# Adding up the squares of six chunks in fp32 on VectorE before the partition sum of an RMSNorm

**Profiler page.** One profiled execution on the slowest core, in us unless ns is written; L12 is line 12 of the kernel. 1 busy time (PEld: TensorE's weight loads), 2 busy tenths in 40 slices (PEclk: granted clock), 3 DMA queues, 4 the chain that ended last, 5 costly groups with the idle time before them and its releaser, 6 DMA issues.

```text
span 3169.5 us, 64607 instructions; the slowest of 8 cores (3147.7 to 3169.5 us)
## 1 busy us (share of the span) xinstructions
PE 3081.1 (97%) x25368; PEld 2343.7 (74%) x25368; DVE 1313.6 (41%) x2362; ACT 1240.2 (39%) x1826; POOL 459.3 (14%) x860
## 2 busy tenths in 40 slices
PE   4799999999999999999999999999999999999999
PEld 2577877778787787876767777777777778777767
DVE  2634525254362533525335252442625335252321
ACT  4524435154442534434253252533515344252420
POOL 1011111111111111111111111111111111111111
PEclk9899999999999999999999999999999999999999
DMA  8496968869697796978978678786877969778775
GB/s 164 79 147 99 161 109 132 134 110 159 98 143 125 126 149 101 155 119 159 154 132 145 110 131 136 114 134 99 146 121 122 138 96 151 111 126 140 129 131 107
DMA packets 153031, 407.54 MB, mean 129 GB/s; under 512 B 29472, under 2 KB 42912, under 8 KB 152736
## 3 DMA queue, kind: packets, MB, share of 16 engines
q0 software_dynamic: 127360, 378.59, 75.3%
q1 hardware_dynamic: 25376, 24.82, 2.8%
HBM read 768.73 MB, written 14.20 MB: 247 GB/s over the span
## 4 chain that ended last, share of the span: by engine, by line
PE 92%; DMA 4%; DVE 1%; ACT 1%; issue 1%; SPq 0%; DVEq 0%; ACTq 0%; POOLq 0%
PE ps L484 87%; PE ps L486 5%; DMA x<-xT 2%; DMA o_vp<-stg 1%; DMA x<-memT 1%; DMA yT<-x 1%; DVE mx L503 0%; DMA w<-WA 0%; ACT rs L493 0%; SPq L111 0%; ACT sq L560 0%; DVE xa L503 0%; ACT den L493 0%; DVE x L499 0%; DVE pb L499 0%
## 5 line engine op out<-in xcount | busy, mean ns | idle before, releaser
L484 PE MATMUL ps<-mx,w 128*128 128x288 bf16 x13312 | 1653.1, 286 | 9.4 <-DVE mx L503 6.0
L484 PEld LDWEIGHTS ps<-mx,w 128*128 128x128 bf16 x13312 | 1304.0, 98 | 343.4 <-issue 13.8
L493 ACT ACTIVATE rs<-ps 128x576 f32<-128x576 f32 (+1 forms) x552 | 354.6, 645 | 1224.1 <-PE ps L484 1214.7
L484 PE MATMUL ps<-act,w 128*128 128x288 bf16 (+1 forms) x5648 | 741.8, 287 | 0.0
L499 DVE TENSOR_TENSOR act<-ps,rs 128x576 bf16<-128x576 f32 x352 | 266.8, 758 | 1045.6 <-PE ps L484 1044.5
L484 PEld LDWEIGHTS ps<-act,w 128*128 128x128 bf16 x5648 | 537.2, 98 | 199.0 <-issue 66.2
L111 POOL DMA_DIRECT2D w<-WA x536 | 284.4, 531 | 1754.9 <-PE ps L484 1725.9
L484 PE MATMUL ps<-xa,w 128*128 128x288 bf16 x3328 | 454.3, 290 | 14.5 <-DVE xa L503 11.5
L484 PEld LDWEIGHTS ps<-xa,w 128*128 128x128 bf16 x3328 | 327.8, 99 | 107.1 <-issue 22.3
L499 DVE TENSOR_TENSOR x<-ps,x 128x288 f32<-128x288 f32 (+1 forms) x384 | 212.7, 554 | 238.5 <-PE ps L484 236.2
L560 ACT ACTIVATE sq<-x 128x1152 f32<-128x1152 f32 x128 | 147.3, 1160 | 335.4 <-DVE x L499 245.9
(11 more groups left out here) (95 smaller groups left out, 1242.4 us busy)
## 6 DMA issues: line engine op xcount, KB each, us to landing
w<-WA POOLq DMA_DIRECT2D x536, 512.0 KB, 7.8
w<-WD POOLq DMA_DIRECT2D x256, 352.0 KB, 5.2
x<-xT SPq DMA_DIRECT2D x32, 288.0 KB, 8.9
yT<-x SPq DMA_DIRECT2D x32, 288.0 KB, 6.6
mkcTs<-mkcT POOLq DMA_DIRECT2D x16, 128.0 KB, 8.2
mvcs<-mvc POOLq DMA_DIRECT2D x16, 128.0 KB, 8.8
x<-memT SPq DMA_DIRECT2D x4, 256.0 KB, 21.5
o_mk<-rs SPq DMA_DIRECT2D x8, 128.0 KB, 12.0
```

The costliest lines, as they stand in the source:

```text
L484: fn = lambda e: e.matmul(real(out), real(lhsT), real(rhs), start=first, stop=last)
L493: fn = lambda e: e.activation(out=real(out), in_=real(in_), func=func, scale=scale, bias=bias)
```

**Old kernel.**

- median of 3 runs: 3169.85 us (3167.96 to 3431.68)
- profiled execution, its own time: 3171.0 us
- its span, slowest core: 3169.5 us (cores 3147.7 to 3169.5)
- granted TensorE clock, mean of a core: 0.991 to 0.993
- busy: TensorE matmul / VectorE / ScalarE: 3081.1 (97%) / 1313.6 (41%) / 1240.2 us (39%)
- chain of work that ended last: PE 92%, DMA 4%, DVE 1%, ACT 1%, issue 1%

**Computes.**

```python
def rms_norm(x, g):
    xf = x.astype(jnp.float32)
    xf = xf * lax.rsqrt(jnp.mean(xf * xf, axis=-1, keepdims=True) + EPS)
    return xf.astype(x.dtype) * g

def layer(x, ...):                     # x: (B, L, 1024)
    u = rms_norm(x, attn_norm_g) @ w_in
    ...                                # window attention a, short conv cy, memory attention mo
    mix = concat([rms_norm(a, ..), rms_norm(cy, ..), rms_norm(mo, ..)])
    h = x + mix @ w_out
    gate, up = split(rms_norm(h, ffn_norm_g) @ w_gate_up, 2)
    return h + (silu(gate) * up) @ w_down, ...
```

**Modification.** In `xnorm` the squares of chunk pairs (0,1), (2,3) and (4,5) are added up in fp32 in the first `sq` tile by two VectorE additions over 2 x 576 elements. One more addition folds that tile's two halves into a bf16 `sqs` tile, and one pair of matmuls sums it over the partitions. The pair (6,7) goes its old way. A norm so has four matmuls in place of eight; its VectorE additions are two of 1152 elements and two of 576, in place of four of 576. The first square now waits for chunks 2 and 3 to be written instead of 4 and 5; the first matmuls wait for chunks 6 and 7 as before. The first `sq` tile stays taken until the fold.

```diff
--- before.py
+++ after.py
@@ -572,10 +572,21 @@
             return rs
 
         def xnorm(g, l, gj, dst, dkey):
-            u = V("U")
-            for i in range(4):
-                yield from square_sum(xc(g, 2 * i, 2), xk(g, 2 * i, 2 * i + 1), ones1024[:], "ones1024", u, i == 0, i == 3,
-                                      xk(g, 4, 5) if i == 0 else (), xk(g, 6, 7) if i == 0 else ())
+
+            u, p = V("U"), V("sq")
+            for i in range(3):
+                q = p if i == 0 else V("sq")
+                yield Op("act", [(lambda e, i=i, q=q: e.activation(out=sq[q.idx][:], in_=real(xc(g, 2 * i, 2)), func=AF.Square),
+                                xk(g, 2 * i, 2 * i + 1), [("sq", q)], True, 200 + 0.833 * 2 * T, None)],
+                       after=xk(g, 2, 3) if i == 0 else ())
+                if i:
+                    yield o_tt(lambda: sq[p.idx][:], lambda: sq[p.idx][:], lambda q=q: sq[q.idx][:], ALU.add, 2 * T,
+                               [("sq", p), ("sq", q)], [("sq", p)])
+            r = V("sqs")
+            yield o_tt(lambda: sqs[r.idx][:], lambda: sq[p.idx][:, 0, :], lambda: sq[p.idx][:, 1, :], ALU.add, T, [("sq", p)], [("sqs", r)])
+            yield o_pe([mm(ub(u, si, H), ones1024[:], lambda si=si: sqs[r.idx][:, H * si:H * si + H], True, False, [("sqs", r), "ones1024"],
+                           bk(u, si), H, si == 1) for si in range(2)], xk(g, 6, 7))
+            yield from square_sum(xc(g, 6, 2), xk(g, 6, 7), ones1024[:], "ones1024", u, False, True)
             rs = yield from rsqrt(u)
             for c in range(8):
                 yield o_stt(dst[:, c, :], xc(g, c), gcol(l, gj + c), lambda: rsb[rs.idx][:], T, xk(g, c) + [("rs", rs)],
```

**Estimate beforehand.** The prediction took TensorE to bound the kernel: 3169.85 us less 15.7 us for 128 removed matmuls, with VectorE's extra 39 us almost wholly hidden and waits and order counted as nothing, gave 3154 us, range 3138 to 3172 us.

**Outcome.** New time over old: 0.9983, so close to no change.

The changed kernel took 3165.45 us against 3169.65 us, median of 20 runs each; the ratio is 0.9983, with a 95% interval of 0.9976 to 0.9991, which is 2.9 to 7.6 us (middle 5.4) less. A few runs of every kernel fall in a slower state with a lower granted clock; medians are over all runs, while ratios and intervals are of the other runs alone.

What follows compares the result with a forecast made beforehand.

Steps and rivals of the forecast that it cites:

- The price of a matmul: Ones matmuls in the 32 norms on TensorE: four removed per norm save 0.49 us, 15.7 us in all.
- the one on the order: Whole kernel: fewer waiting matmuls may save a few microseconds, a changed static order may cost as much; both counted as nothing.
- VectorE has room, so almost none of it should reach the end: Norm additions on VectorE: 39 us more on an engine idle over half the time, almost none lengthening the kernel.
- The slow way that the prediction named: VectorE's longer additions delay evacuations and other norms' squares; all 39 us become TensorE waits, 3193 us; no separate chance given.

**Why the prediction was wrong.**

**The size was, the direction was not.** Forecast were 15.7 us less, measured 5.4 (2.9 to 7.6). The time came out inside the stated range, at a third of the forecast gain. The main cause: the list scheduler built a new order of all instructions around the change, and in that order five stages (1, 3, 5, 7 and 8 of 16) came out 10.6 us longer than forecast; TensorE idles 8.3 us more in them, mostly behind DMAs, and by an estimate from the granted clock loses 1.7 us more to the lower clock that follows such waits.

**The price of a matmul was right.** Four matmuls at 0.49 us a norm, 15.7 us in all: with the 128 matmuls left out and the old order kept, the kernel took 3155.6 us against 3168.4 (10.8 us less by the ratio, 7 to 15), undisturbed stages fell by 0.98 us, the eight matmuls of a stage, and the mean of the cores by 15.1 us. The last stage gave nothing, since TensorE idles there at the norm anyway (11.7 us before, 12.3 without the matmuls). In the changed kernel the undisturbed stages gave 0.77 us.

**The step that failed** was the one on the order: fewer matmuls that wait "may cut a few microseconds, and a changed static order may cost as much. I count both as nothing". The order did cost. The waits did not become fewer either: of the 28.3 us that TensorE waited for the sums before, 7.9 lay in stages 7 and 8, behind loads of x, and not at the start or the end; in the changed kernel it is 33.6 us, of which 12.9 lie there (slowest core of each). The cost by stages (one token group in one layer, 16 in all), in the mean of eight cores:

- 5.6 us against the forecast in stages 1, 3 and 5 (2.67 us longer, where 2.94 less was due): `rs` tiles, which the norms use for their logarithms, were given out again while stores of the memory keys and values still read them, ScalarE waited and TensorE behind it. With the same order but these stores reading another tile, the three stages became 5.9 us shorter and the wait was gone (3150.7 us in all, 3168.4 for the kernel before on the same chip). This cause is shown. The same edit left these three stages of the kernel before as they were (0.00 us), but took 10.2 us off its stage 0 (7.9 off that of the changed kernel), which is not shown to be this hold alone.
- 5.0 us in stages 7 and 8 (3.01 us longer, where 1.96 less was due): the last pair of ones matmuls of a freshly loaded group stood 6 down-projection matmuls earlier, TensorE came to it 1.6 us earlier in the stage, and the load of x that it needs landed 1.4 us later. With this pair fifty matmuls later the idle time of the two stages fell from 12.0 to 3.7 us; the kernel before, edited alike, went from 5.0 to 0.4 (in all four these stores read another tile). That the place sets the wait is shown. Why the load lands later is open, and so is how much of the 5.0 us comes back in every run: the kernel before, in its old order, idled 9.3 us in these stages in one trace and 5.0 in another, in which only the stores of memory keys and values were changed.
- 1.4 us in the last stage, where the forecast counted matmuls off the path. Against these stands stage 0, 2.8 us better than forecast by luck: TensorE idles 2.8 us more there, but by the granted clock loses 3.8 us less to its lower level.

With these stores reading another tile and the ones matmuls of stages 7 and 8 placed later, in both kernels, the change was worth 7 to 9 us (3133.9 against 3142.0 us). Most of the rest to 15.7 is still in stages 7 and 8.

**"VectorE has room, so almost none of it should reach the end" was right here and badly argued.** VectorE became 38.4 us busier on the slowest core (39 were forecast), and on its slowest core TensorE does not wait for the sums in stages 1 to 6, nor between 1995 and 2990 us. But the same long additions put into the old order, where they stand behind the last chunk of x, cost 14 us by the ratios (3171.1 against 3155.6 us) on an engine that is busy 43% of the time. Room in the mean says nothing of the place; what made it hold is that the new order has the long additions before the last chunks arrive (by the traces; no run has the new order with short additions). The slow way that the prediction named (all 39 us showing, 3193 us) did not come.

**What to carry to other kernels.**

In a kernel whose order comes from a scheduler, price a change as two terms: the work removed from the bound engine, and a new order, which here took back about 10 of the 15.7 us. Keep the old order and take only the instructions out to measure the first term by itself; then look in the new trace for waits of the bound engine that the old one did not have. If they end on DMAs, look at how long the scheduler believes a DMA to take. Counting the x loads as landing 6 us later took 9 to 13 us off the kernel before and 12 to 15 off the changed one (mean of the cores, and ratios), more than the change itself; it was tried only where the stores of memory keys and values read another tile, which leaves out their right data.

**What the runs showed of the hardware.**

A store of 128 KB holds its source tile long: from issue to landing `o_mk` took 10.1 us and `o_mv` 14.9 us in the median of the kernel after (12.0 and 8.7 us before), and the loads of x (288 KB) 8.2 us. The scheduler's model counts a store of 128 KB as landed after 2.4 us where the queues are free (1.5 + 0.42 + 0.5). The Trainium skill, "DMA: Bandwidth & Descriptors", section "Anatomy of one DMA — SWDGE (gpsimd) path", puts the fixed part of a transfer that GpSimd issues at about 2 us, plus its bytes at 436 GB/s, an estimate of 2.3 us for 128 KB by that page. This trace does not agree: its loads of 128 KB that GpSimd issues (`mkcTs`, `mvcs`) took 8.2 us, with weights streaming in besides (DMA share 0.81 and 0.80 in the two stretches shown). The stores and the loads of x are issued by SyncE, for which that section states nothing.

A long wait of TensorE can be followed by a stretch at the lower clock: around and after the wait of 7.23 us the granted clock was 0.50 from 1466.40 to 1473.20 us, and 1.00 after that. A store also delays the next load into its tile: in stage 7 the last load of x was issued 0.06 us after the store of y had landed, on each core of the kernel after.
